# Attention items of two query blocks, weighted sums amid the projection steps, and the layer norm's sums all on GpSimd

**Profile.** The page is one execution under the profiler, slowest core; times in us unless marked ns, Lnnn a source line. Parts: engine busy times, 40 slices in busy tenths (PEclk is TensorE's granted clock), DMA queues, the critical chain, the costliest instruction groups (busy, mean ns, idle before and its releaser), DMA issues.

```text
span 1392.5 us, 26410 instructions; the slowest of 8 cores (1385.0 to 1392.5 us)
## 1 busy us (share of the span) xinstructions
PE 1318.5 (95%) x9152; PEld 722.0 (52%) x9152; DVE 685.4 (49%) x972; ACT 559.6 (40%) x1087; POOL 406.5 (29%) x491
## 2 busy tenths in 40 slices
PE   3879999999899899989899999999999999999997
PEld 2445556666666666757444444544444444444443
DVE  4769983365566566467744444952222333111223
ACT  4635433376577577576721221731111332111111
POOL 3729994164155136042000000721100111000000
PEclk9989999999999999999999999999999999999999
DMA  9575542323224204174561112618844113444011
GB/s 243 181 188 158 135 136 55 79 67 81 47 52 121 51 23 113 40 129 108 150 136 21 26 16 68 205 32 152 154 76 86 48 46 72 77 77 78 16 61 61
DMA packets 59936, 127.52 MB, mean 92 GB/s; under 512 B 7184, under 2 KB 33824, under 8 KB 59680
## 3 DMA queue, kind: packets, MB, share of 16 engines
q0 software_dynamic: 24416, 56.14, 23.6%
q1 hardware_dynamic: 34096, 64.98, 14.1%
q10 hardware_dynamic: 1296, 4.72, 1.2%
HBM read 155.06 MB, written 22.63 MB: 128 GB/s over the span
## 4 chain that ended last, share of the span: by engine, by line
PE 82%; issue 4%; DVE 3%; ACT 3%; POOL 3%; DMA 3%; SPq 1%; DVEq 0%; ACTq 0%; POOLq 0%
PE ps L343 63%; PE ps L1756 8%; PE ps L1444 4%; PE ps L1146 2%; PE ps L1118 2%; DMA xin<-x_own 2%; POOL usum L505 1%; ACT lnd L1264 1%; DMA u<-u_d 1%; PE ps L1745 1%; DVE xsp L762 1%; SPq L442 1%; PE ps L1640 1%; DVE tmp L1336 1%; POOL stat L481 1%
## 5 line engine op out<-in xcount | busy, mean ns | idle before, releaser
L343 PE MATMUL ps<-h2T,wf 128*128 128x512 bf16 x1408 | 304.2, 379 | 0.0
L343 PEld LDWEIGHTS ps<-h2T,wf 128*128 128x128 bf16 x1408 | 137.8, 98 | 166.1
L343 PE MATMUL ps<-hT_own,wq 128*128 128x512 bf16 x768 | 184.9, 389 | 4.1 <-ACT qT L1206 3.3
L1806 DVE TENSOR_TENSOR aT<-sgf,ps 128x512 bf16<-128x512 f32 x88 | 60.5, 688 | 237.1 <-PE ps L343 237.1
L1773 ACT ACTIVATE sgf<-ps 128x512 f32<-128x512 f32 x88 | 52.7, 599 | 244.9 <-PE ps L343 244.9
L1756 PE MATMUL ps<-wf,aT 128*128 128x512 bf16 x660 | 144.1, 379 | 0.0
L1336 DVE SCALAR_TENSOR_TENSOR tmp<-ps,bias 128x256 f32<-128x256 f32 (+3 forms) x296 | 128.1, 496 | 6.8 <-PE ps L1118 5.1
L343 PE MATMUL ps<-hT_own,wglu 128*128 128x512 bf16 (+1 forms) x640 | 120.1, 342 | 6.9 <-DVE uT L782 4.4
L1226 ACT ACTIVATE P<-tmp 128x256 bf16<-128x256 f32 (+2 forms) x256 | 106.5, 466 | 43.8 <-DVE tmp L1336 43.6
L343 PEld LDWEIGHTS ps<-hT_own,wq 128*128 128x128 bf16 x768 | 71.7, 99 | 87.3 <-issue 17.6
L343 PE MATMUL ps<-hT_own,hT_halo 128*128 128x512 bf16 x512 | 116.4, 379 | 0.0
(11 more groups left out here) (150 smaller groups left out, 1823.5 us busy)
## 6 DMA issues: line engine op xcount, KB each, us to landing
wf<-w_f POOLq DMA_DIRECT2D x55, 512.0 KB, 6.5
wq<-w_qkv POOLq DMA_DIRECT2D x12, 768.0 KB, 8.4
xin<-x_own SPq DMA_DIRECT2D x16, 512.0 KB, 10.8
x<-x_own SPq DMA_DIRECT2D x16, 512.0 KB, 17.4
y<-x SPq DMA_DIRECT2D x15, 512.0 KB, 2.6
bias<-bias SPq DMA_DIRECT2D x12, 512.0 KB, 6.5
xin<-x_halo ACTq DMA_DIRECT2D x9, 512.0 KB, 5.7
u_d<-uT SPq DMA_DIRECT2D x8, 520.0 KB, 4.7
```

The lines of the kernel that those rows point to most:

```text
L343: ins = e.matmul(out, l, r, start=(start and i == 0), stop=(stop and i == len(pairs) - 1))
L1806: e.tensor_tensor(out=self.aT[:, j, qq * 512:(qq + 1) * 512], in0=self.sgf[n % 2][:, :], in1=self.bank[self.p6_pair(n) + 1][:, :], op=ALU. ...
```

**Old kernel.**

| what | value |
|---|---|
| median of three executions | 1397.24 us |
| profiled execution, its own time | 1394.07 us |
| its span, slowest core | 1392.5 us |
| TensorE busy with matmuls | 1318.5 us (95%) |
| VectorE, ScalarE, GpSimd busy | 685.4, 559.6, 406.5 us |
| GpSimd busy, stretch 150 to 200 us, of 50 | 49.60 us |
| GpSimd busy, stretch 200 to 250 us, of 50 | 21.21 us |
| TensorE busy, stretches 100 to 150 and 150 to 200 us, of 50 each | 46.17, 48.38 us |
| TensorE busy, stretches 350 to 400, 450 to 500, 550 to 600 and 650 to 700 us, of 50 each | 44.77, 45.06, 45.25, 46.33 us |
| TensorE busy, stretches 300 to 350, 400 to 450, 500 to 550 us, of 50 each | 50.00, 49.66, 49.86 us |

**Computes.**

```python
h = rms_norm(x, g_pre_mix)
q, k, v, glu_in, z_ga, z_gc = split(h @ w_in)
# attention, per head group: softmax over 256 keys (own block of 128 and the one before it) for each block of 128 queries
s = q @ k.T * 64 ** -0.5 + bias          # masked to 0..128 steps back
o = softmax(s) @ v                       # three groups merged by their softmax denominators
# convolution mixer
u = (a + b_a) * sigmoid(gate + b_gate)
u = causal_depthwise_conv(u, w_dw) + b_dw          # 31 taps, 1024 channels
u = silu(layer_norm(u, g_ln, b_ln)) @ w_conv_out + b_conv_out
x = x + rms_norm((sigmoid(z_ga) * (o @ w_attn_out) + sigmoid(z_gc) * u) @ w_mix_out)
x = x + rms_norm(swiglu_ffn(rms_norm(x)))
```

**Change tried.** Six things change. An attention item is now two query blocks with the key blocks that they need, eight items in every unit (96 in all); its scores for both heads fill one PSUM pair, with the heads taken alternately, and one bias addition of 128x1024 and one exponential of 128x1024 (two where the first block is masked) serve it. The middle key block of an item multiplies 256 columns of P at once. The weighted sums of the group before stand in the middle of a group's projection steps and no longer around its last one, and the normalisation after a head pair stands elsewhere in the queues. GpSimd adds all 32 quarters, so the 48 matmuls of the layer norm sums leave TensorE (the last four, on `usum`, stay). The stores of the quarters are issued from SyncE's queue. The 15 halo tiles go evenly over groups c = 2 to 7.

```diff
-NPOOL = 20
+NPOOL = 32
...
 def unit_items(u):
+
+    nb = unit(u)[5]
+    return [divmod(2 * i, nb) for i in range(8)]
+
+
+def item_parts(u, idx):
+
     hp, g, s, dl, M, nb, KW = unit(u)
-    return [(c, [j for j in (j0, j0 + 1) if j <= nb]) for c in range(dl) for j0 in range(0, nb + 1, 2)]
-
-
-def item_cols(u, j, jj):
-    nb = unit(u)[5]
-    return jj * 256 + (128 if j == 0 else 0), jj * 256 + (128 if j == nb else 256)
+    c, b = unit_items(u)[idx]
+    if nb > 1:
+        return [(c, b, b, 0, 128), (c, b + 1, b, 128, 256), (c, b + 2, b + 1, 384, 128)]
+    return [(c + i, j, 0, 256 * i + 128 * j, 128) for i in range(2) for j in range(2)]
 
...
+        nstep = 4 * (KC - 2)
+        self.halo_step = {(2 + i * nstep // 15 // 4, i * nstep // 15 % 4): 17 + i for i in range(15)}
...
     def halo_tile(self, c, tt):
 
-        n = 17 + 4 * (c - 2) + tt
-        return n if c >= 2 and tt >= 0 and n < 32 else None
+        return self.halo_step.get((c, tt))
...
+        for n in range(6, 22):
             self.pA_load(e, n)
...
         spread(0)
         spread(1)
+        def store(m):
+            e.wait_ge(*tk.at("cv", m // 4, m % 4))
+            for k in range(2):
+                e.dma_start(out=self.s_d[CG * (2 * m + k):CG * (2 * m + k + 1)].rearrange("c f t -> f c t"),
+                            in_=self.cst[m % 6][:, k * TP:(k + 1) * TP]
+                            ).then_inc(*tk.dma("sd", m % 6, m) if k else tk.dma("sd", m % 6, m, "first"))
+
         for c in range(2, KC):
             taps(c)
             spread(c)
+            for q in range(4):
+                store(4 * (c - 2) + q)
             if c == 5:
                 e.dma_start(out=self.bias[0][:, :, :].rearrange("p a b -> p (a b)"),
...
             e.dma_start(out=self.wg[c % 3][:, :, :], in_=self.w_glu[c]).then_inc(*tk.dma("wg", c % 3, c))
 
-        def store_and_add(c, q):
+        def add(c, q):
 
             if True:
                 m = 4 * c + q
                 e.wait_ge(*tk.at("cv", c, q))
-                for k in range(2):
-                    e.dma_start(out=self.s_d[CG * (2 * m + k):CG * (2 * m + k + 1)].rearrange("c f t -> f c t"),
-                                in_=self.cst[m % 6][:, k * TP:(k + 1) * TP]
-                                ).then_inc(*tk.dma("sd", m % 6, m) if k else tk.dma("sd", m % 6, m, "first"))
                 if m >= NPOOL:
                     return
...
-        def sums(m):
-            e.wait_ge(*tk.at("csq", m))
-            if m == NPOOL:
-                e.wait_ge(*tk.at("ones", 3))
-                e.wait_ge(*tk.at(self.pA_ht(31), 31))
+        def pool_sums():
+
+            e.wait_ge(*tk.at("usum", NPOOL - 1, 1))
+            e.wait_ge(*tk.at("ones", 3))
+            e.wait_ge(*tk.at(self.pA_ht(31), 31))
             for k in range(2):
                 ks = slice(k * TP, (k + 1) * TP)
-                e.matmul(self.bank[7][:, 0:TP], self.smean[:, :], self.cst[m % 6][:, ks],
-                         start=(m == NPOOL and k == 0), stop=False)
-                ins = e.matmul(self.bank[7][:, 0:TP], self.ssq[:, :], self.csq[m % 4][:, ks], start=False, stop=False)
-            ins.then_inc(*tk.inc("sums", m))
-
-        def pool_sums():
-
-            e.wait_ge(*tk.at("usum", NPOOL - 1, 1))
-            for k in range(2):
-                ks = slice(k * TP, (k + 1) * TP)
-                e.matmul(self.bank[7][:, 0:TP], self.smeanf[:, :], self.usum[0][:, ks], start=False, stop=False)
+                e.matmul(self.bank[7][:, 0:TP], self.smeanf[:, :], self.usum[0][:, ks], start=(k == 0), stop=False)
                 ins = e.matmul(self.bank[7][:, 0:TP], self.ssqf[:, :], self.usum[1][:, ks], start=False, stop=(k == 1))
             ins.then_inc(*tk.inc("acc_sum"))
...
             ins.then_inc(*tk.inc("conv", c, q))
-            if m - 2 >= NPOOL:
-                sums(m - 2)
...
             else:
-                sums(30)
-                sums(31)
                 pool_sums()
...
+                e.wait_ge(*tk.at("usum", m - 6, 1))
             for k in range(2):
...
                 if n is not None:
-                    if n + 6 < 32:
-                        self.pA_load(e, n + 6)
+                    if n + 5 < 32:
+                        self.pA_load(e, n + 5)
...
-        self.tmp = [A.alloc("tmp%d" % i, [128, 512], F32) for i in range(3)]
-        self.P = [A.alloc("P%d" % i, [128, 512], BF16) for i in range(6)]
+        self.tmp = [A.alloc("tmp%d" % i, [128, 1024], F32) for i in range(NTMP)]
+        self.P = [A.alloc("P%d" % i, [128, 2, 512], BF16) for i in range(2)]
...
-        self.P += [A.alloc("P%d" % i, [128, 512], BF16) for i in range(6, NP)]
-        self.tmp += [A.alloc("tmp%d" % i, [128, 512], F32) for i in range(3, NTMP)]
+        self.P += [A.alloc("P%d" % i, [128, 2, 512], BF16) for i in range(2, NP)]
...
-        avail = [GROUPS[G][0] for G in range(5, 67) if G not in NORM_AT and G + 1 not in NORM_AT]
+        avail = [gi for G in range(3, 43) if G not in NORM_AT for gi in GROUPS[G]]
         self.ln_item = {avail[m * len(avail) // 32]: m for m in range(32)}
...
-        for h in range(2):
-            bank = self.bank[2 + gi % 2 * 2 + h]
-            if gi >= 2:
-                e.wait_ge(*tk.at("stt", gi - 2, h))
-            else:
-                e.wait_ge(*tk.at("u", KC - 1, -1))
-                e.wait_ge(*tk.at("cv", KC - 1, 3))
-            for jj, j in enumerate(jl):
-                lo, hi = item_cols(u, j, jj)
-                qb0 = j - 1 if j > 0 else 0
-                ins = e.matmul(bank[:, lo:hi], self.kT[s][64 * h:64 * h + 64, c * KW + j * 128:c * KW + (j + 1) * 128],
-                               self.qT[s][64 * h:64 * h + 64, c * M + qb0 * 128:c * M + qb0 * 128 + hi - lo],
-                               start=True, stop=True)
-            ins.then_inc(*tk.inc("sc", gi, h))
+        if gi >= 2:
+            e.wait_ge(*tk.at("stt", gi - 2))
+        else:
+            e.wait_ge(*tk.at("u", KC - 1, -1))
+            e.wait_ge(*tk.at("cv", KC - 1, 3))
+        for c, j, b, col, n in item_parts(u, idx):
+            for h in range(2):
+                hs = slice(64 * h, 64 * h + 64)
+                ins = e.matmul(self.bank[2 + gi % 2 * 2 + h][:, col:col + n],
+                               self.kT[s][hs, c * KW + j * 128:c * KW + (j + 1) * 128],
+                               self.qT[s][hs, c * M + b * 128:c * M + b * 128 + n], start=True, stop=True)
+        ins.then_inc(*tk.inc("sc", gi))
...
-        e.wait_ge(*tk.at("exp", gi, 0))
-        e.wait_ge(*tk.at("exp", gi, 1))
-        for blk, role, pcol, lin in pv_roles(u, unit_items(u)[idx]):
-            grp = lin // 2
-            first = role == "prev" and lin % 2 == 0
-            if first and (u > 0 or grp >= 2):
-                e.wait_ge(*tk.at("acc", u, grp - 2) if grp >= 2 else tk.at("acc", u - 1, 6 + grp))
-            for h in range(2):
-                c0 = h * 256 + lin % 2 * 128
-
-                ins = e.matmul(self.bank[6 + grp % 2][:, c0:c0 + 128],
-                               self.V[s][:, blk, h:h + 2, :].rearrange("p e d -> p (e d)"),
-                               self.P[(2 * gi + h) % NP][:, pcol:pcol + 128], start=(first and h == 0),
-                               stop=(closes_group(role, lin) and h == 1))
-            if closes_group(role, lin):
-                ins.then_inc(*tk.inc("pv", u, grp))
-                ins = None
-
-        if ins is not None:
-            ins.then_inc(*tk.inc("pvi", gi))
+        e.wait_ge(*tk.at("exp", gi))
+        if gi >= 2:
+            e.wait_ge(*tk.at("acc", gi - 2))
+        parts = sorted(item_parts(u, idx), key=lambda part: -part[4])
+        for h in range(2):
+            for i, (c, j, b, col, n) in enumerate(parts):
+                at = h * 256 + (col // 256 * 128 if n == 128 else 0)
+                ins = e.matmul(self.bank[6 + gi % 2][:, at:at + n],
+                               self.V[s][:, c * (nb + 1) + j, h:h + 2, :].rearrange("p e d -> p (e d)"),
+                               self.P[gi % NP][:, h, col:col + n], start=(h == 0 and i == 0),
+                               stop=(h == 1 and i == len(parts) - 1))
+        ins.then_inc(*tk.inc("pv", gi))
...
-            for u, k in work[:-1]:
+            half = len(work) // 2
+            for u, k in work[:half]:
                 self.p2_proj(e, u, k)
-            for gi in before[:-1]:
+            for gi in before:
                 self.p2_pv(e, gi)
-            for u, k in work[-1:]:
+            for u, k in work[half:]:
                 self.p2_proj(e, u, k)
-            for gi in before[-1:]:
-                self.p2_pv(e, gi)
...
-        for h in range(2):
-            n = 2 * gi + h
-            t, p = self.tmp[n % NTMP], self.P[n % NP]
-            e.wait_ge(*tk.at("stt", gi, h))
-            if n >= NP and h == 0:
-                self.p2_wait_pv(e, gi - NP // 2)
-            if jl[0] == 0 and unit(u)[5] > 1:
```

(151 more changed lines are left out.)

36 lines of the change are left out of this document (10 added, 26 removed).

**Effect.** Run time went down by 1.0%.

The kernel with the change takes 1383.17 us (median of four executions); the kernel before took 1397.03 us beside it. The ratio is 0.9899 with a 95% interval of 0.9876 to 0.9921. The time lies in the range of 1352 to 1391 us, but the gain is half of the forecast: 14 us, not 26.

A forecast was written before the change was run, and what follows sets the result against it. TensorE's work and waits were taken to set the pace in both stages touched; the terms -13.2 + 4 - 3 - 6.6 + 5.3 - 10 - 4 gave -27.5 us, about 1370 us; predicted 1371 us, range 1352 to 1391 us.

The forecast's parts named there:

- The edits of the first stage: Up to the first scores: matmuls removed, GpSimd's late sums and relief from 100 to 200 us, together 12 us gained.
- The matmuls taken off TensorE: Layer norm sums: removing 48 matmuls saves 11.6 us, plus a wait of 1.6 us, -13.2 us.
- GpSimd's late sums: Ahead of the remaining projection steps: TensorE waits for its last sum, plus some backlog, about +4 us.
- The relief of 3 us between 100 and 200 us: First stage: with GpSimd rid of stores and halo tiles spread, 3 of TensorE's 5.5 us lost come back.
- The attention stage's sum: Attention stage: weighted sums -6.6, scores +5.3, waits -10 and handovers -4 us, -15.3 us in all.
- scores: Attention stage: 512 narrow and 128 wide matmuls take 49 instead of 44 us, +5.3 us, unless alternating heads overlap.
- weighted sums: Attention stage: 512 matmuls of 128 columns and 128 of 256 replace 768 of 128: 67.7 becomes 61, -6.6 us.
- TensorE waiting: Attention stage: fewer, wider VectorE and ScalarE instructions and the moved normalisation win back 10 us of waits.
- handovers: Attention stage: 96 items instead of 148 spare handovers, -4 us by estimate.
- The strongest way to the other side: Single PSUM pair per item and late GpSimd sums cost about 0.8 us in each of 48 groups: 1405 us.

The follow-up runs named there:

- the attention part of the change alone: Full change with the first stage put back as before (20 quarters summed by GpSimd, 12 by TensorE, stores on GpSimd's queue, halo tiles beside four groups): ratio 0.9877.

**Why the prediction was right in its range and wrong in its sum.**

The main cause of the outcome: the attention part of the change alone makes the kernel 1.2% faster (ratio 0.9877), nearly all of it in the attention stage, 424.3 to 408.9 us. The edits of the first stage, which the forecast credited with 12 us, gave none, because their new waits ate what they saved: the first scores came at 256.3 us before and at 257.4 us after, although the first convolution started 3.0 us earlier, for a cause that was not looked for.

**The matmuls taken off TensorE were over-priced.** The layer norm sums of the last 12 quarters went from TensorE to GpSimd, and the forecast took the busy time of their 48 matmuls, 11.6 us, as what TensorE would get back. In the timeline of the kernel before they start 0.11 us apart, at a granted clock of 1.00:

```profile
208.66 0.27 PE L587 MATMUL ps<-cst,smean 128*128 128x256 bf16 x1
208.76 0.27 PE L589 MATMUL ps<-csq,ssq 128*128 128x256 bf16 x1
208.87 0.27 PE L587 MATMUL ps<-cst,smean 128*128 128x256 bf16 x1
208.98 0.27 PE L589 MATMUL ps<-csq,ssq 128*128 128x256 bf16 x1
```

48 of them are 5.3 us. The wait of 1.5 us before the first of them went too, as forecast. The 0.27 us of each includes its way through the pipeline, which the next one overlaps; the busy column of these two groups, which alternate, shows 0.24 us for each, so the overlap stands in both. The Trainium skill, "TensorE: Matmul & The Clock Gate", section "Back-to-back issue gap", gives the gap between isolated warm matmuls as columns / 2.4 + 2.5 ns, 109 ns for 256 columns; the trace agrees with 0.11 us, here with a weight load before each.

**GpSimd's late sums were under-priced.** The forecast put +4 us on them, for the last sum and a backlog. The tail, from the first projection to the last sums, went from 32.2 to 36.2 us although the matmuls of 10 quarters (4.4 us) had left it: 8.4 us in all, by difference. The wait for the last sum is 2.4 us of it. What the forecast missed is VectorE: while GpSimd adds, VectorE's four builds of convolution weights take 9.56 us instead of 5.69, and the evacuation of a projection behind them comes late. TensorE waits 4.1 us for it, then runs eight matmuls in 3.3 us instead of 1.9, at a granted clock of 0.50 (219.0 to 221.9 us), where the kernel before had 1.00 from 205 to 240 us. Together these are 7.9 us of the 8.4. With the sums of the last 12 quarters back on TensorE the builds took 5.70 us and the tail 32.1 us. The Trainium skill, "SBUF — State Buffer", section "SBUF: two separate sides", has VectorE and GpSimd share a pair of ports as an exclusive lock, taken by a VectorE instruction with two SBUF inputs against a GpSimd one that reads SBUF; the trace agrees, as both engines go in step at 2.4 us each, somewhat under the sum of the 1.42 and 1.16 us that they take alone.

**The relief of 3 us between 100 and 200 us did not come.** TensorE's waits from the first convolution to the first projection were 6.8 us before and 7.0 us after, mean of the eight cores. GpSimd was relieved of the stores of the convolution's output, but they went into SyncE's queue, which issues in order. There they wait behind a DMA round trip of up to 12 us; ScalarE, which needs the stored quarter's buffer six quarters later, waited 17.8 us in that stretch on core 1, and TensorE up to 6.4 us at a time. Behind that wait of 6.4 us, 32 matmuls took 9.6 us instead of 7.07, with a granted clock of 0.50 from 169 to 173 us. With 12 buffers instead of 6 ScalarE's wait vanished on every core, and the stretch, 114.0 us with the change, was 109.5 us in the profiled execution. With 12 buffers and the 48 matmuls back on TensorE it was 112.7 us and the kernel 1374.51 us (ratio 0.9852): the stores' issues also held up the load of the convolution taps. How much of this is the landing's and how much the queue's order is not separated, since the stretch varies by 12 us between cores of one execution. No run varied the place of the halo tiles alone, the other half of the expected relief.

**The attention stage's sum was right, by errors that cancel.** Forecast -15.3 us, measured -15.2 as the mean of the cores: that is luck, as the terms show. Adding up the pieces of TensorE's timeline from start to start, waits left out, on core 1:

| part of the attention stage | before | after | difference | forecast |
|---|---|---|---|---|
| scores | 35.5 us in 76 blocks | 26.4 us in 48 | -9.1 | +5.3 |
| weighted sums | 51.5 us in 148 blocks | 44.3 us in 48 | -7.2 | -6.6 |
| projections between them | 320.8 us | 324.0 us | +3.2 | 0 |
| TensorE waiting | 18.2 us | 16.4 us | -1.8 | -10 |
| handovers | in the rows above | in the rows above | | -4 |
| total | 426.1 us | 411.1 us | -15.0 | -15.3 |

- The weighted sums gained 7.2 us, but not by the width of 256 columns, which the forecast had priced. In one block, 16 narrow matmuls and 12 of which four are wide take the same time to the start of the next piece: 274.60 - 273.71 = 0.89 us and 418.89 - 418.01 = 0.88 us.

```profile
273.71 1.06 PE L1110 MATMUL ps<-P,V 128*128 128x128 bf16 x16
274.60 3.62 PE L320 MATMUL ps<-hT_own,wq 128*128 128x512 bf16 x16
```
```profile
418.01 1.05 PE L1110 MATMUL ps<-P,V 128*128 128x256 bf16 x12
418.89 0.61 PE L320 MATMUL ps<-hT_halo,wq 128*128 128x128 bf16 x8
```

  Nor is it the number of blocks. In the kernel before, four narrow ones take 0.23 us when a projection comes next, 57 ns each as in a block of 16, and 0.32 us when scores (L1118) come next:

```profile
381.07 0.39 PE L1146 MATMUL ps<-P,V 128*128 128x128 bf16 x4
381.30 1.89 PE L343 MATMUL ps<-hT_own,wq 128*128 128x512 bf16 x8
383.02 0.39 PE L1146 MATMUL ps<-P,V 128*128 128x128 bf16 x4
383.34 0.40 PE L1118 MATMUL ps<-qT,kT 64*128 64x128 bf16 x8
```

  What costs is a switch between the score matmuls, which use 64 rows of the array, and those that use 128: about 0.1 us each way. In the kernel before, weighted sums stand right ahead of the scores in about 71 groups, which is 6.8 us by estimate (0.096 us each). With the change projections stand there, and the switch is booked with them: their last matmul of 512 columns takes 312 ns to the start of the scores, against 216 ns to the start of weighted sums. The switches in both directions fell from 151 to 95, worth 5 to 7 us by estimate. The forecast had all handovers at 4 us.
- The scores were to cost more by their narrower matmuls; they cost 9.1 us less. The forecast had priced them at 74 ns each by busy time, unless the two heads overlap. They overlap: 16 narrow ones take 0.55 us to the start of the next piece, 34 ns each, where weighted sums of the same 128 columns take 56 ns:

```profile
379.77 0.62 PE L1085 MATMUL ps<-qT,kT 64*128 64x128 bf16 x16
380.32 1.90 PE L320 MATMUL ps<-hT_own,wq 128*128 128x512 bf16 x8
```

  It is not new with the change either: the kernel before issued one head after the other, and its blocks of 8 matmuls of 256 columns, the same work, also took 0.55 us (median of 12 on core 1). With that order put back in the changed kernel the scores took 26.8 us and the attention stage 407.6 us. Of the 9.1 us, some 2.6 are the 28 fewer switches out of the blocks. Another 3.7 are four blocks, one at the start of the stage and one behind each of three head pairs, that went at the pace of the bias additions in the kernel before and took 1.26 to 1.36 us instead of 0.40. The rest, some 3 us, is not accounted for. These estimates come from the timelines; no run varied the switches or the size of the items alone.
- The waits were to shrink by 10 us and shrank by 1.8 us on core 1, or by 5.5 with the four slow score blocks. At the end of each head pair the wait changed its owner, not its length. TensorE before, where it waited for a bias addition queued behind the normalisation:

```profile
370.86 1.36 PE L1118 MATMUL ps<-qT,kT 64*128 64x128 bf16 x8 [3.46 <-DVE tmp L1336]
```

  and with the change, where the weighted sums wait for `acc`:

```profile
385.59 1.87 PE L1110 MATMUL ps<-P,V 128*128 128x128 bf16 x16 [3.37 <-DVE acc L1261]
```

  Its chain of waits in the changed kernel shows VectorE's queue in that place: two bias additions of 1.2 us, two products of the normalisation, and then the copy into `acc` that frees the bank:

```profile
380.66 0.92 DVE tmp L1279
...
381.81 1.21 DVE tmp L1279
383.02 0.59 DVE oT L1228
...
383.64 0.70 DVE oT L1228
...
384.43 1.02 DVE acc L1261
...
385.59 0.85 PE ps L1110 x8
```

  Over the whole stage this is 10.4 us on `acc` after, 12.6 us on the bias addition before. Behind such a wait TensorE runs on at the lower clock in both kernels: the 16 matmuls above take 1.66 us to the start of the next piece instead of 0.89, with a granted clock of 0.50 from 385.8 to 389.1 us, and the kernel before has 0.50 from 371 to 374 us. So a wait costs more than its own length.

The strongest way to the other side that was named, a wait of 0.8 us in each of the 48 groups for the single PSUM pair of an item, did not come: on none of the eight cores does the changed kernel show a wait of the scores for the bias addition. (On top of the forecast of 1370 us it would have given 1408 us, not the 1405 that the forecast names.)

**What to carry to other kernels.**

Price matmuls that are to be removed by the distance of their starts in the timeline, not by the busy column: here 0.11 us instead of 0.24. A wait that goes, or comes, is worth more than its length where the clock falls behind it. Before work moves to an idle-looking engine or queue, ask what stands behind it in order there, and which other engine slows down beside it: GpSimd's additions made VectorE's weight builds 1.7 times as long, and stores in SyncE's queue held up a buffer, then ScalarE, then TensorE. Where matmuls of 64 rows alternate with those of 128, count the switches: here they cost 0.1 us each, and the width of the matmuls nothing.

**What the runs showed of the hardware.**

- A matmul of 128 columns in a block of weighted sums, each with its own weight load, costs TensorE 56 ns from start to start (0.89 us / 16) at a granted clock of 1.00. The Trainium skill, "TensorE: Matmul & The Clock Gate", section "Back-to-back issue gap", gives about 81 ns for such a sustained stream and about 56 ns for the isolated gap; the trace shows the lower figure.
- From a 128-row matmul to a 64-row one, or back, TensorE loses about 0.1 us (medians of core 1): a 512-column projection takes 312 ns to the start of the scores against 216 ns to the start of weighted sums, a 128-column weighted sum 152 ns against 56, and the last 128-column score of a block 148 ns to the next piece, where a pair of them inside the block takes 56 to 60.
- Right behind a wait of 3.4 to 6.4 us the granted clock was 0.50 in every wait shown here, and the matmuls behind it took longer: 3.3 us for eight of 512 columns instead of 1.9.
- The 64 store issues are not free on any queue: a pair for one quarter takes 1.2 us of GpSimd in the kernel before, and eight took 5.2 to 8.2 us of SyncE's queue with the change (core 1), 9.6 us with 12 buffers and the sums back on TensorE (core 5).
- The same kernel on eight cores differs by 12 us in one stretch of 110 us: from the first convolution to the first projection took 106.9 us on core 3 of the changed kernel, where ScalarE waited 6.8 us for stores to land, and 119.2 us on core 1, where it waited 17.8 us.
